# A hybrid attention layer on one core: attention scores issued one iteration sooner, and row maxima ahead of the output scaling on VectorE

## The chip, the core and the metric

One core of one Trainium2 chip runs the whole layer. The metric is device time of one execution in microseconds (us); three executions of the kernel before gave 499.07, 497.94 and 498.95 us, median 498.95 us. TensorE multiplies matrices into PSUM, VectorE and ScalarE work on PSUM and SBUF, GpSimd on SBUF alone, and SyncE issues most of the DMAs. Each engine works through its own queue in the written order, and engines wait for one another on semaphores.

## The reference, cut to what matters

A layer over 1024 tokens of width 1024. One input projection gives queries, keys and values of three attention branches and a gate path z. Branch a is sliding-window attention with 8 query heads, window 128 and a learned sink per head; branch b is dilated attention with 4 heads whose three dilations are merged by their softmax denominators; branch c attends 256 memory tokens with 4 heads. Each branch output is RMS-normalised, multiplied by a gain and by silu(z), all three are concatenated, projected with w_out, added to alpha*x and layer-normalised:

```python
p = jnp.exp(s - m[..., None])            # m: row maximum (with the sink in branch a)
o = jnp.einsum('nbhgqk,nbkhd->nbqhgd', (p / denom[..., None]).astype(v.dtype), vv)
y = y * g_branch[l] * jax.nn.silu(z)     # y: the three normalised branches
y = jnp.einsum('bse,ed->bsd', y, w_out[l])
x = layer_norm(DEEPNORM_ALPHA * x + y, ln_gain[l], ln_bias[l])
```

## The kernel before, in words

The first 179 us are projections. Every fp32 operand is split into a high and a low part, so a product takes three matmuls (high*high, high*low, low*high). Rotated queries and keys are spilled to HBM and read back in the layout that attention wants.

From then on the kernel runs `ITERATIONS` = 89 iterations of a software pipeline over 80 units (`UNITS`, ten for each block of 128 tokens). A unit is one head of branch b or two heads of a or c. All loops are unrolled; the order on every engine is the order in which the Python loops write it, and no planner reorders it. Iteration v holds:

- TensorE (lines 1075 to 1086): `score(v - 1)`, `transpose_probs(v - 2)`, one part of the filler, `transpose_y` where one is due, the rest of the filler, and `times_v(v - 3)`. The filler is large products that need nothing of attention: up to iteration 32 the gate products (lines 949 to 953, 925 to 930), from iteration 33 the output products of block after block (`out_products`, line 1061). The filler is what the other engines' work on a unit is to hide behind.
- VectorE (lines 1576 to 1623): `unit_out(v - 4)` (divides by the denominator, lines 1564 to 1570), `unit_max(v - 1)` (mask, row maximum and, for branch b of blocks 4 to 7, a merge of far keys, lines 1497 to 1548), `unit_sides(v - 2)` (line 1484), the gate multiplication (line 1466), the multiplication of turned branch outputs by the gate (line 1594), the sums of an output half with the residual and their statistics (lines 1609 and 1612), and in iterations 30 to 36 the low part of w_out (line 1618).
- ScalarE (lines 1241 to 1277): `unit_pt(v - 2)` copies turned probabilities out of PSUM (line 1220), `unit_exp(v - 1)` takes the exponentials (line 1205), then the sigmoid, RMS and LayerNorm steps of the iteration.
- SyncE (lines 758 to 778): queries of a unit into one of `QS` = 4 buffers, each load behind the scores that used the buffer last; further gate weights, output weights, residuals and stores.

The waits that matter here: `score(u)` and `transpose_probs(u - 2)` wait for the exponentials (`probs_ready`); `times_v(u)` waits until VectorE has scaled the outputs that stood in `o_ps` before (`o_done`, line 1002; the middle unit of a group of three that share the bank has no such wait, `pair_place`); `unit_out` waits for `times_v` (`pv_done`, line 1560); `unit_max` waits for the scores (`wide_full`); the sum of an output half waits for the last product of that half (`out_full`, line 1608). Scores rotate through three PSUM banks, transposes through two. The sums of halves stand in iterations `RES_AT`: of the first halves of blocks 0 to 6 in 39, 43, 50, 57, 64, 73 and 80, of the second halves in 40, 47, 54, 61, 69, 78 and 83.

Of the kernel before, what the change touches and what calls it, by code (L numbers as in the profile page):

```python
# [99 lines left out]
UNITS = units()  # L100
# [13 lines left out]
            7: (18, (18, 19, 19, 20)), 8: (22, (22, 23, 23, 24)), "g0": (26, (27, 27)), "g1": (27, (28, 28))}  # L114
QS = 4
QUERIES_AT = 28
GATES = 2 * FT
LAST_TILE_AT = 2 * GATE_ITERATIONS * (FT - 1)

# [39 lines left out]
def halves_at(v):  # L159
# [5 lines left out]
    if v in (LAST_TILE_AT + 3, LAST_TILE_AT + 4):  # L165
        return [v - LAST_TILE_AT - 3 + GATES - 2]
    return [n] if step == GATE_ITERATIONS - 1 and 0 <= n < GATES - 2 else []

# [68 lines left out]
def pair_place(u):  # L237

    if not far_tiles(u) and not (0 < u < len(UNITS) - 1 and far_tiles(u - 1) and far_tiles(u + 1)):
        return None  # L240
    place = u % UB - 1
    return place % 4 if place % 4 < 3 else None
# [7 lines left out]
def values_by(u):  # L250

    return u + 1 + {None: 0, 0: 2, 1: -1, 2: 0}[pair_place(u)]


def outs_at(v):

    u = v - 4
    if not 0 <= u < len(UNITS) or pair_place(u) == 0:
        return []
    return [u - 2, u] if pair_place(u) == 2 else [u]  # L260
# [86 lines left out]
def layer(nc, x, x_t, mem_t, w_qkv, w_gate, w_mem, b_in, sinks, g_branch, w_out, ln_gain, ln_bias,  # L347
# [4 lines left out]
    n_jobs, n_units = len(jobs), len(UNITS)  # L352

    with ExitStack() as ctx:
# [252 lines left out]
        def _(sp):  # L607
# [89 lines left out]
            def load_queries(u):  # L697

                i, g, heads = query_heads(u)
                n = heads.stop - heads.start  # L700
                if u >= QS:
                    sp.wait_ge(wide_full, scores_turn(u - QS) + 1)
                sp.wait_ge(*spills(query_job(u)))
                for twin in range(2):
                    if UNITS[u][0] == "c":
                        dst = q_pair[u % QS][twin * HD:(twin + 1) * HD, :, :]
                        src = q_spill[i, g, heads.start // 2].rearrange("(h d) t -> d h t", d=HD)
                        sp.dma_start(f32(dst), src).then_inc(q_in[u % QS], 16)
                        continue
                    for half in range(2):  # L710
                        row = twin * HD + half * HD // 2
                        dst = q_pair[u % QS][row:row + HD // 2, 0:n, :]
                        src = q_spill[i, g, half].rearrange("(h d) t -> d h t", d=HD // 2)[:, heads, :]
                        sp.dma_start(f32(dst), src).then_inc(q_in[u % QS], 16)

            for n in range(n_jobs):
# [11 lines left out]
                if before in plan.turned and kinds[jobs[before][0]][0] in ("mk", "kb"):  # L728
                    load_turned_keys(before)
                if n >= QUERIES_AT:  # L730
                    load_queries(n - QUERIES_AT)
            for u in range(n_jobs - QUERIES_AT, QS):
                load_queries(u)
# [22 lines left out]
                sp.dma_start(out[0, i * P:(i + 1) * P, :], res[i % 2][:, :]).then_inc(stored[i % 2], 16)  # L756

            for v in range(ITERATIONS + 3):
                if QS <= v + QS - 1 < n_units:
                    load_queries(v + QS - 1)  # L760
                if FAR_VALUES_AT <= v < FAR_VALUES_AT + CLASSES:
                    load_far_values(v - FAR_VALUES_AT)
                for f in range(2, FT):
                    if v == GATE_LOAD_AT[f]:
                        load_gate(f)
                for k in range(FT):
                    if v == WO_LOAD_AT[k]:
                        load_wo(k)
                if v == WO_LOAD_AT[FT - 1]:
                    sp.dma_start(gain[:, :], ln_gain[0].partition_broadcast(P)).then_inc(ln_in, 16)  # L770
                    sp.dma_start(bias[:, :], ln_bias[0].partition_broadcast(P)).then_inc(ln_in, 16)
                    load_residual(0)
                    load_residual(1)
                for i in range(NB):
                    if v == NORM_AT[i] + 2:
                        store(i)
                    if v == NORM_AT[i] + 3 and i + 2 < NB:
                        load_residual(i + 2)
# [5 lines left out]
        def _(pe):  # L784
# [197 lines left out]
            def transpose_probs(u):  # L982
                pe.wait_ge(probs_ready, u + 1)
                tiles = turn_tiles(u)
                for c, _ in plan.pt_chunks(u):
                    n, bank = bank_of(narrow, plan.narrow, ("probs", u, c))
                    if n >= 2:
                        pe.wait_ge(narrow_read[n % 2], n // 2)
                    for j, col in enumerate(tiles[4 * c:4 * c + 4]):
                        t = pe.transpose(bank[:, j * P:(j + 1) * P], prob[u % 2][:, col:col + P], ident[:, :])  # L990
                    t.then_inc(narrow_full, 1)
# [81 lines left out]

            filler(0, 0)
            for v in range(ITERATIONS):
                if 0 <= v - 1 < n_units:
                    score(v - 1)
                if 0 <= v - 2 < n_units:
                    transpose_probs(v - 2)
                if v:  # L1080
                    filler(v, 0)
                for i, j in stage_at(v, Y_AT):
                    transpose_y(i, j)
                filler(v, 1)
                if 0 <= v - 3 < n_units:
                    times_v(v - 3)
# [194 lines left out]
        def _(dve):  # L1281
# [292 lines left out]
            dve.wait_ge(negated, 3)  # L1574
            dve.wait_ge(mask_a_in, 48)
            for v in range(ITERATIONS):
                for u in outs_at(v):
                    unit_out(u)
                if 0 <= v - 1 < n_units:
                    unit_max(v - 1)  # L1580
                if 0 <= v - 2 < n_units and two_tiles(v - 2):
                    unit_sides(v - 2)
                for n in halves_at(v - 1):
                    half_silu(n)
                for i, j in stage_at(v, Y_AT):
                    n, bank = bank_of(narrow, plan.narrow, ("y", i, j))
                    dve.wait_ge(narrow_full, n + 1)
                    tiles = len(BRANCH_TILES[j])
                    z = zt[:, BRANCH_TILES[j][0]:BRANCH_TILES[j][-1] + 1, i * P:(i + 1) * P]
                    y = bank[:, 0:tiles * P].rearrange("p (f t) -> p f t", f=tiles)  # L1590
                    if j == 1:
                        z = z.rearrange("p f (m c) -> p f m c", c=CLASSES)
                        y = y.rearrange("p f (c m) -> p f m c", c=CLASSES)
                    dve.tensor_tensor(z, y, z, ALU.mult).then_inc(narrow_read[n % 2], 1)
                for i in stage_at(v, NORM_AT):
                    s = i % 2
                    if i == NB - 1:
                        continue
                    dve.wait_ge(ln_rstd_ready, i + 1)
                    dve.scalar_tensor_tensor(ln_shift[:, s:s + 1], moments[:, s, 0:1], -1.0, ln_rstd[:, s:s + 1],  # L1600
                                             ALU.mult, ALU.mult).then_inc(ln_shift_ready, 1)
                for half in range(2):
                    for i in stage_at(v, RES_AT[half]):
                        if i == NB - 1:
                            continue
                        cols = slice(half * HALF, (half + 1) * HALF)
                        dve.wait_ge(res_in[i % 2], 16 * (i // 2 + 1))
                        dve.wait_ge(out_full, 2 * i + half + 1)
                        dve.scalar_tensor_tensor(res[i % 2][:, cols], res[i % 2][:, cols], ALPHA, long_ps[half][:, :],
                                                 ALU.mult, ALU.add).then_inc(res_sum, 1)  # L1610
                        dve.wait_ge(res_sum, 2 * i + half + 1)
                        dve.bn_stats(stats[:, i % 2, half, :], res[i % 2][:, cols]).then_inc(ln_part, 1)
                for k in wo_tiles(v):
                    if k in WO_POOL:
                        dve.wait_ge(wo_rounded_pool, WO_POOL.index(k) + 1)
                    else:
                        dve.wait_ge(wo_rounded, k + 1 - sum(m < k for m in WO_POOL))
                    dve.scalar_tensor_tensor(wo_lo[:, k, :], wo_raw[:, k, :], g_col[:, k:k + 1], f32(wo_hi[:, k, :]),
                                             ALU.mult, ALU.subtract).then_inc(wo_split, 1)
                for i in stage_at(v, STATS_AT):  # L1620
                    if i < NB - 1:
                        dve.wait_ge(ln_part, 2 * i + 2)
                        dve.bn_aggr(moments[:, i % 2, :], stats[:, i % 2, :, :]).then_inc(ln_stats, 1)
# [140 lines left out]
```

## Time and profile before

| | us |
|---|---|
| median of 3 runs | 498.95 (497.94 to 499.07) |
| the profiled execution | 498.86 |
| its span, first to last instruction | 496.4 |
| TensorE matmul busy | 486.2 |
| TensorE weight loads busy | 430.7 |
| VectorE busy | 311.3 |
| ScalarE busy | 224.8 |
| GpSimd busy | 76.5 |

The profile is of one execution. Its times are from the start of the span, and the difference between 498.86 and 496.4 us lies around it. Matmul ends are modelled: one row of a 128x256 matmul says 280 ns, while the next one starts some 120 ns later. So a matmul's price is read from start to start. A row of the timeline may merge several instructions (x4 behind it says how many), and "[0.34 <-ACT prob L1205]" says that the engine was idle for 0.34 us before it, until the instruction named.

### The profile page before, as it was taken

How to read it: one execution, taken by the hardware profiler on the slowest of the kernel's cores; microseconds unless marked ns; L12 is line 12 of the kernel's file. 1: busy time of each engine (PE TensorE's matmuls, PEld its weight loads, DVE VectorE, ACT ScalarE, POOL GpSimd, SP SyncE). 2: the span in 40 equal slices, each digit the busy share in tenths (PEclk: the TensorE clock that was granted, in tenths of full speed). 3: DMA queues.
4: the chain of work that ended last, by engine and by line, in shares of the span. 5: the costliest groups of instructions: out<-in, count | busy, mean ns of one | idle time of the engine just before them, and what ended most of it. 6: DMA issues, size and time to landing. Idle time of an engine off the chain costs nothing.

```text
span 496.4 us, 8988 instructions
## 1 busy us (share of the span) xinstructions
PE 486.2 (98%) x3142; PEld 430.7 (87%) x3142; DVE 311.3 (63%) x893; ACT 224.8 (45%) x509; POOL 76.5 (15%) x54
## 2 busy tenths in 40 slices
PE   8999999999999999999999999999999999999994
PEld 7999987888889988888888888899888898888884
DVE  4868534466676953434534468976767968777734
ACT  5632202213121234564545669847374656454540
POOL 0000000000000000111011103223232323231424
PEclk9999999999999999999999999999999999999998
DMA  8975362437653344532331347723333334241022
GB/s 287 377 250 130 123 216 86 124 131 244 182 193 104 127 146 131 160 87 87 97 97 45 104 157 258 256 56 104 115 104 102 111 93 153 66 146 54 1 86 85
DMA packets 51835, 67.92 MB, mean 137 GB/s; under 512 B 9552, under 2 KB 41296, under 8 KB 51792
## 3 DMA queue, kind: packets, MB, share of 16 engines
q1 hardware_dynamic: 51216, 66.31, 42.6%
q10 hardware_dynamic: 576, 1.05, 0.6%
q8 instruction: 26, 0.43, 0.4%
q14 instruction: 17, 0.14, 0.1%
HBM read 51.31 MB, written 16.02 MB: 136 GB/s over the span
## 4 chain that ended last, share of the span: by engine, by line
PE 92%; DVE 3%; ACT 1%; DMA 1%; issue 1%; SPq 0%; DVEq 0%; ACTq 0%
PE long_ps L1061 16%; PE o_ps L1008 10%; PE narrow L990 5%; PE long_ps L950 5%; PE long_ps L952 5%; PE long_ps L951 5%; PE wide L978 4%; PE wide L979 4%; PE long_ps L879 3%; PE wide L879 3%; PE wide L881 3%; PE long_ps L881 3%; PE long_ps L880 3%; PE wide L880 3%; PE wide L852 2%; PE wide L851 2%
## 5 line engine op out<-in xcount | busy, mean ns | idle before, releaser
L1142 ACT ACTIVATE spill<-turn 128x512 fp32r<-128x512 f32 x21 | 13.3, 632 | 101.4 <-DVE turn L1382 70.1
L1658 POOL TENSOR_TENSOR g_lo<-g_raw,g_hi 128x1024 fp32r<-128x1024 f32 x6 | 14.3, 2386 | 267.9 <-ACT g_hi L1147 267.9
L1061 PE MATMUL long_ps<-wo_hi,y_hi 128*128 128x512 f32 (+1 forms) x128 | 52.1, 407 | 0.0
L1061 PE MATMUL long_ps<-wo_lo,y_hi 128*128 128x512 f32 (+1 forms) x128 | 51.5, 402 | 0.0
L1061 PE MATMUL long_ps<-wo_hi,y_lo 128*128 128x512 f32 (+1 forms) x128 | 50.9, 398 | 0.0
L950 PE MATMUL long_ps<-x_hi,g_hi 128*128 128x512 f32 x112 | 46.3, 413 | 0.0
L1220 ACT ACTIVATE prob_t<-narrow 128x512 f32<-128x512 f32 (+3 forms) x52 | 26.5, 509 | 42.9 <-PE narrow L990 42.7
L952 PE MATMUL long_ps<-x_hi,g_lo 128*128 128x512 f32 x112 | 44.0, 393 | 0.0
L951 PE MATMUL long_ps<-x_lo,g_hi 128*128 128x512 f32 x112 | 43.8, 391 | 0.0
L1674 POOL TENSOR_TENSOR y_lo<-zt,y_hi 128x256 fp32r<-128x256 f32 (+1 forms) x24 | 22.3, 927 | 111.3 <-ACT y_hi L1263 111.3
L990 PE MATMUL narrow<-ident,prob 128*128 128x128 f32 x224 | 38.2, 275 | 0.9 <-ACT prob L1205 0.8
L1205 ACT ACTIVATE prob<-prob,nb 128x384 f32<-128x384 f32 (+5 forms) x32 | 19.3, 603 | 35.9 <-DVE prob L1544 33.4
L1008 PEld LDWEIGHTS o_ps<-v_a,prob_t 128*128 128x128 f32 x240 | 31.7, 191 | 2.6
L1567 DVE RECIPROCAL rden<-o_ps 128x1 f32<-128x1 f32 (+1 forms) x48 | 7.9, 165 | 40.3 <-PE o_ps L1008 36.9
L1564 DVE TENSOR_TENSOR den_all<-o_ps,gap_exp 128x2 f32<-128x2 f32 x32 | 5.0, 155 | 43.2 <-PE o_ps L1008 43.2
L1008 PE MATMUL o_ps<-v_a,prob_t 128*128 128x66 f32 x240 | 30.2, 268 | 0.0
L990 PEld LDWEIGHTS narrow<-ident,prob 128*128 128x128 f32 x224 | 26.5, 140 | 3.7 <-ACT prob L1205 1.9
L1061 PEld LDWEIGHTS long_ps<-wo_hi,y_lo 128*128 128x128 f32 x128 | 24.2, 189 | 3.5
L1526 DVE CUSTOM_DVE_ANT_0 prob<-wide,mask_b 128x512 f32<-128x512 f32 (+3 forms) x48 | 25.3, 552 | 2.8 <-DMA q_spill<-spill 2.4
L1061 PEld LDWEIGHTS long_ps<-wo_hi,y_hi 128*128 128x128 f32 x128 | 24.2, 189 | 3.2
L1061 PEld LDWEIGHTS long_ps<-wo_lo,y_hi 128*128 128x128 f32 x128 | 24.2, 189 | 3.0
L1298 DVE TENSOR_TENSOR w_lo<-w_raw,w_hi 128x512 fp32r<-128x512 f32 x32 | 20.9, 686 | 9.4 <-ACT w_hi L1101 9.3
(206 smaller groups left out, 1402.5 us busy)
## 6 DMA issues: line engine op xcount, KB each, us to landing
q_spill<-spill SPq DMA_DIRECT2D x32, 256.0 KB, 2.5
q_pair<-q_spill SPq DMA_DIRECT2D x128, 64.0 KB, 2.0
w_raw<-in_w_qkv SPq DMA_DIRECT2D x12, 512.0 KB, 5.2
x_raw<-in_x_t SPq DMA_DIRECT2D x16, 256.0 KB, 8.0
g_raw<-in_w_gate SPq DMA_DIRECT2D x8, 512.0 KB, 4.0
q_pair<-q_spill SPq DMA_DIRECT2D x32, 128.0 KB, 2.9
q_pair<-q_spill SPq DMA_DIRECT2D x128, 32.0 KB, 1.8
wo_raw<-in_w_out SPq DMA_DIRECT2D x8, 512.0 KB, 4.5
```

Source lines behind the costliest of these rows:

```text
L879: pe.matmul(dst, w_hi[s][:, k, f], x_hi[:, k, cols], start=(k == 0), stop=False)
L880: pe.matmul(dst, w_hi[s][:, k, f], x_lo[:, k, cols], start=False, stop=False)
L881: mm = pe.matmul(dst, w_lo[s][:, k, f], x_hi[:, k, cols], start=False, stop=(k == KT - 1))
L950: pe.matmul(dst, g_hi[f % 2][:, k, :], x_hi[:, k, cols], start=(k == 0), stop=False)
L951: pe.matmul(dst, g_hi[f % 2][:, k, :], x_lo[:, k, cols], start=False, stop=False)
L952: mm = pe.matmul(dst, g_lo[f % 2][:, k, :], x_hi[:, k, cols], start=False, stop=(k == KT - 1))
L990: t = pe.transpose(bank[:, j * P:(j + 1) * P], prob[u % 2][:, col:col + P], ident[:, :])
L1008: mm = pe.matmul(o_ps[:, at_col:at_col + VW], prob_t[w][:, col % HALF:col % HALF + P], v_tile(u, t, hh), start=(t == mine[0][0] and place ...
L1061: mm = pe.matmul(out_bank[lo][:, 0:width], y, w[:, k, lo:lo + width], start=(k == 0 and p == 0), stop=(n in part_done))
L1220: act.activation(prob_t[w % 4][:, 0:size], bank[:, 0:size], ACT.Copy).then_inc(narrow_read[n % 2], 1)
L1526: ttr = dve.tensor_tensor_reduce(prob[s][:, to:to + hi - lo], bank[:, 0:hi - lo], mask_b[:, off + lo:off + hi], 1.0, -3e38, ALU.add, ALU.m ...
L1674: pool.tensor_tensor(y_lo[:, f, cols], zt[:, f, cols], f32(y_hi[:, i % QO, f, :]), ALU.subtract)\
```

## The change

A function `scores_at(v)` says which units' scores TensorE issues in iteration v. Up to iteration 7 it is unit v - 1 as before, in iteration 8 it is units 7 and 8, and from then on unit v. `EARLY` = 8 is that iteration. On TensorE the transposes of unit v - 2 now come ahead of the scores in each iteration. SyncE's loads of queries follow: behind the scores of unit u it issues the queries of unit u + 4, as before, in the iteration in which u is scored. On VectorE `unit_max(v - 1)` stands ahead of `unit_out(v - 4)`. Nothing else is moved: ScalarE's and GpSimd's orders, `RES_AT` and `times_v` stay.

```diff
+EARLY = 8
+def scores_at(v):
+    if v < EARLY:
+        return [v - 1] if v else []
+    return [u for u in ((v - 1, v) if v == EARLY else (v,)) if u < len(UNITS)]
@@ SyncE
-                if QS <= v + QS - 1 < n_units:
-                    load_queries(v + QS - 1)
+                for u in scores_at(v):
+                    if u + QS < n_units:
+                        load_queries(u + QS)
@@ TensorE
-                if 0 <= v - 1 < n_units:
-                    score(v - 1)
                 if 0 <= v - 2 < n_units:
                     transpose_probs(v - 2)
+                for u in scores_at(v):
+                    score(u)
@@ VectorE
+                if 0 <= v - 1 < n_units:
+                    unit_max(v - 1)
                 for u in outs_at(v):
                     unit_out(u)
-                if 0 <= v - 1 < n_units:
-                    unit_max(v - 1)
```

## Rows read from the trace of the kernel before

**Rows 1.** The page: span, and busy time with share of the span.
```profile
span 496.4 us, 8988 instructions
PE 486.2 (98%) x3142; PEld 430.7 (87%) x3142; DVE 311.3 (63%) x893; ACT 224.8 (45%) x509; POOL 76.5 (15%) x54
```
**Rows 2.** Waits: who waited for whom, us in total, times, longest.
```profile
DVE den_all L1564 <- PE o_ps L1008: 43.2, 26, 3.3
...
PEld narrow L990 <- ACT prob L1205: 1.9, 5, 0.5
```
**Rows 3.** Timeline, transposes without a wait, then two of eight with one.
```profile
388.33 0.28 PE L979 MATMUL wide<-k_a,q_pair 128*128 128x256 f32 x1
388.45 0.49 PE L990 MATMUL narrow<-ident,prob 128*128 128x128 f32 x3
...
363.51 0.28 PE L979 MATMUL wide<-k_c,q_pair 128*128 128x256 f32 x1
364.09 0.44 PE L990 MATMUL narrow<-ident,prob 128*128 128x128 f32 x2 [0.30 <-ACT prob L1205]
...
441.66 0.28 PE L979 MATMUL wide<-k_a,q_pair 128*128 128x256 f32 x1
442.27 0.66 PE L990 MATMUL narrow<-ident,prob 128*128 128x128 f32 x4 [0.34 <-ACT prob L1205]
```
**Rows 4.** Timeline of VectorE and ScalarE ahead of 442.27 us.
```profile
438.25 0.16 DVE L1564 TENSOR_TENSOR den_all<-o_ps,gap_exp 128x2 f32<-128x2 f32 x1 [1.31 <-PE o_ps L1008]
...
438.91 0.69 DVE L1526 CUSTOM_DVE_ANT_0 prob<-wide,mask_b 128x512 f32<-128x512 f32 x1
...
441.55 0.67 ACT L1205 ACTIVATE prob<-prob,nb 128x448 f32<-128x448 f32 x1 [4.05 <-DVE prob L1544]
```
**Rows 5.** Timeline, iterations 73 and 74, VectorE and TensorE.
```profile
443.23 0.39 PE L1061 MATMUL long_ps<-wo_hi,y_lo 128*128 128x512 f32 x1
...
443.73 0.69 DVE L1609 SCALAR_TENSOR_TENSOR res<-res,long_ps 128x512 f32<-128x512 f32 x1
...
445.06 0.14 DVE L1564 TENSOR_TENSOR den_all<-o_ps,gap_exp 128x2 f32<-128x2 f32 x1
...
445.65 0.68 DVE L1526 CUSTOM_DVE_ANT_0 prob<-wide,mask_b 128x512 f32<-128x512 f32 x1
...
447.81 0.56 PE L1008 MATMUL o_ps<-v_b,prob_t 128*128 128x66 f32 x4
...
448.10 0.68 DVE L1484 TENSOR_TENSOR prob_t<-narrow,sides 128x512 f32<-128x512 f32 x1
```
**Rows 6.** Timeline of the weight loads, iteration 74.
```profile
447.35 0.19 PEld L1061 LDWEIGHTS long_ps<-wo_lo,y_hi 128*128 128x128 f32 x1
447.58 0.64 PEld L1008 LDWEIGHTS o_ps<-v_b,prob_t 128*128 128x128 f32 x4
```
**Rows 7.** Timeline, iterations 57 and 58.
```profile
389.91 0.39 PE L1061 MATMUL long_ps<-wo_hi,y_lo 128*128 128x512 f32 x1
...
390.50 0.68 DVE L1609 SCALAR_TENSOR_TENSOR res<-res,long_ps 128x512 f32<-128x512 f32 x1
...
394.26 0.68 DVE L1484 TENSOR_TENSOR prob_t<-narrow,sides 128x512 f32<-128x512 f32 x1
...
394.47 0.55 PE L1008 MATMUL o_ps<-v_b,prob_t 128*128 128x66 f32 x4
```
**Rows 8.** Timeline, iterations 31 to 33.
```profile
300.80 0.42 DVE L1594 TENSOR_TENSOR zt<-narrow,zt 128x256 f32<-128x256 f32 x1 [1.26 <-PE narrow L1037]
...
308.37 1.00 PE L1008 MATMUL o_ps<-v_c,prob_t 128*128 128x66 f32 x8
...
308.65 0.74 DVE L1466 SCALAR_TENSOR_TENSOR zt<-long_ps,z_bias,gate_e 128x512 f32<-128x512 f32 x1
```
**Rows 9.** Busy time of each engine in stretches (windows).
```profile
300.00:318.40 18.40, 18.40 (x119) 16.18 (x118) 17.05 (x41) 17.01 (x40) 6.42 (x3) 1.00 0.85 287
...
182.00:470.00 288.00, 287.07 (x1871) 252.68 (x1869) 186.14 (x598) 168.97 (x419) 66.16 (x41) 1.00 0.38 114
```

## Prediction

> **What bounds the kernel now.** Read the busy times first: TensorE's matmuls fill 98% of a span of 496.4 us, VectorE 63% and ScalarE 45% [rows 1]. So TensorE sets the time, and the change can only give back time in which TensorE waits, or add some. Read the waits next: hardly anything stands on TensorE. In the attention part the one wait of size is that of the transposes for the exponentials, 1.9 us in 5 pieces on the weight loads [rows 2]. That view counts idle time after modelled ends and misses small waits, so read start to start. Where nothing is late, the first transpose starts 0.12 us behind the last score matmul (388.33 to 388.45). At 441.66 it starts 0.61 us behind it, at 363.51 0.58 us [rows 3]. Eight pairs after iteration 8 are longer than 0.12 us or close to it; the two shown are the longest, the others start 0.40, 0.30, 0.19, 0.17, 0.15 and 0.11 us behind (pairs of the same lines near 449.0, 381.6, 415.3, 429.3, 462.9 and 456.0 us). Their excess over 0.12 us is 1.56 us, and a transpose behind a wait also runs some 0.06 us longer in all (0.66 us for four at 442.27, where unhurried ones take 0.60): 8 x 0.06 = 0.5 us more. Together 2.0 us. This is all that an earlier score can win: a cap of 0.4% of the span.
>
> Why are they late? At the longest one VectorE stood idle for 1.31 us until TensorE had finished the values product of the iteration before, scaled the output, started the maximum at 438.91, and the exponential began at 441.55, right behind the end of the maximum, after ScalarE had been idle for 4.05 us [rows 4]. In that iteration VectorE waits first and works for long then. It waits 43.2 us in all at line 1564 alone [rows 2].
>
> **The change part by part.**
>
> *Scores sooner.* The same matmuls run, one iteration sooner; none is added or removed. A score of branch a or c is four 256-wide matmuls of 0.12 us start to start [rows 3], 0.47 us; one of branch b with two 512-wide chunks is four of 0.23 us, as the weight loads are spaced [rows 6], 0.93 us; of block 5 (512 and 256 columns) 0.70 us. Without waits TensorE then reaches each transpose at the same time as before (the score that stood ahead of it has moved, another has come in an iteration sooner), but filler and values product of iteration v come later by the score of unit v. I take the new neighbours (values product to transpose, score to filler) at no cost: the trace shows score to transpose at the ordinary 0.12 us. Bounds: from nothing to 0.02 us in each of 72 iterations, 1.4 us, and as much below nothing.
>
> *Maxima first.* VectorE's work is the same, permuted. The maximum now has its input an iteration ahead, so it fills the idle time that stood before the output, and the exponential moves up by that idle time plus the output's scaling: at 438.25 by 1.31 + 0.66 = 1.97 us [rows 4] against 0.55 us of lateness. At seven of the eight places the gain is of that kind (0.5 to 2.1 us against at most 0.3 us, or none idle but a backlog that the fill of earlier idle time has taken away). At 364.09 ScalarE was the late one, its exponential before having waited for VectorE; that one moves up about as far. I take all 2.0 us as removed; bounds 1.2 (the two at 364.09 and 449.00 stay, of 0.5 and 0.3 us) and 2.0.
>
> *What is late next: the scaled output.* `unit_out(v - 4)` now stands behind a maximum of up to 2.45 us (445.65 to 448.10), and the values product of iteration v waits for it. Mostly the maximum is done while VectorE would have waited. But where VectorE was held until late in iteration v - 1 by something that only TensorE's filler gives, it starts the maximum late and the output later still. Three such places stand in the trace.
>
> (a) Iteration 74, behind the sum of a half in 73. The sum starts at 443.73, 0.1 us behind the end of the product from 443.23 [rows 5]: it is tied to TensorE. From there the order is output (445.06), maximum (445.65), sides (448.10). With the order changed the output ends where the sides began. Against the course without the old wait (0.55 us), TensorE's product is later by the score of unit 73, 0.93 us: output done at 448.10 - 0.55 + 0.93 + 0.1 (its last write and the signal) = 448.6. TensorE's load for the values product was at 447.58 [rows 6], then at 447.58 - 0.55 + 0.47 = 447.5. New wait 1.1 us.
>
> (b) Iteration 58. The sum at 390.50 began 0.2 us behind the product's end (389.91 + 0.39), so of 0.70 us of score it gives 0.1 us back and shifts by 0.6: output done at 394.26 + 0.6 + 0.1 = 394.96 [rows 7]. The values product began at 394.47, its load 0.23 us sooner as in [rows 5, 6]: 394.24 + 0.47 = 394.71. New wait 0.25 us.
>
> (c) Iterations 32 to 35. VectorE waited 1.26 us for a transposed y, started at 300.80 and then had no idle time (17.05 of 18.40 us busy, the rest ahead of 300.80) [rows 8, 9]. That y now comes 0.46 us later. In iteration 33 the output ends where the gate multiplication started, 308.65 + 0.46 + 0.1 = 309.2; the load for the values product comes at 308.37 - 0.23 + 0.47 = 308.6. New wait 0.6 us, once: the outputs of the next two iterations are 0.5 to 0.6 us late by the same reckoning, which the shift covers.
>
> At the other sums of halves (43, 50, 64, 80) the next maximum is short, or the unit has no such wait, and there is 0.1 us or more to spare; in 47, 54, 61, 69 and 78 the half was finished an iteration before. Each of the three new waits is at least zero, if VectorE gains a lead that I don't see, and at most its whole maximum, some 1.2 + 0.6 + 0.6 us more in all (half of 2.45, 1.8 and 1.2 us).
>
> *Loads of queries.* Each still has four iterations between issue and use, some 13 us; nothing new waits. SyncE reaches its other loads of an iteration up to 0.5 us later, hidden by iterations of 3.4 us.
>
> *The tail.* Past iteration 80 there are no maxima and no scores to move; the end of the kernel is untouched.
>
> Sum: 498.86 us (the profiled execution, 0.09 us below the median shown) - 2.0 + 1.1 + 0.25 + 0.6 = 498.8; I give 498.9, since a wait or two of 0.1 us will stand that I have at zero.
>
> A rule weighed. The Trainium skill, Perfetto Trace Analysis, section Identifying the Most-Contended Engine, says that matmul busy time is a poor measure of TensorE's headroom and that the busy share of weight loads is to be read. From 182 to 470 us the loads are busy 252.68 of 288.00 us [rows 9], 35.3 us idle, where I find 2 us of waiting. By the rule there would be more to win than my cap. The trace speaks for the cap: a load of 0.19 us each 0.23 us leaves 0.04 us idle with nothing late [rows 6].
>
> **The rivals.**
> - *The lead suffices.* VectorE, no longer waiting 43.2 us for outputs, is ahead everywhere, and (a) to (c) don't arise: 498.86 - 2.0 = 496.9. For it: VectorE is idle for a third of its time. Against: in (a) and (c) it is tied to TensorE by a row. Chance 0.11.
> - *More than the cap.* TensorE gains at the loads too. If a tenth of the 35.3 us were waiting: 498.86 - 3.5 = 495.4. Chance 0.02.
> - *Slower: outputs late.* The lead does not carry from one iteration to the next, so that each long maximum of blocks 4 to 7 holds the output back. In the trace before, one such maximum already ends 0.5 us behind the load of its iteration's values product (448.10 against 447.58) [rows 5, 6]. Eight more iterations with a two-chunk unit at 0.4 us each are 3.2 us; with the sum above 498.8 + 3.2 = 502.0, with half of them 500.4. It decides once VectorE starts a maximum less than 0.6 us sooner than before. Chance 0.08.
> - *The change moves less than it says.* ScalarE copies turned probabilities ahead of each exponential, and for that it waits for TensorE's transposes, which have not moved. Then the old waits stay beside the new: 498.86 + 1.95 = 500.8. Against: ahead of the late exponentials stands a unit of branch a, whose probabilities VectorE copies, and ScalarE was idle 4.05 us [rows 4]. Chance 0.04.
>
> **How the numbers follow.** The swap of waits has 0.75, its own range 498.0 to 499.8. 0.3% of the time, about what a measurement of this kernel can tell from no change, is 1.5 us. Faster by more: nearly all of 0.11, the 0.02, and 0.01 of the swap, 0.14. Slower by more: 0.07 and 0.03 of the last two and 0.02 of the swap, 0.12. The rest, 0.74, is within. The range reaches to the first rival and to half of the third: 496.9 to 500.4.
>
> **What would show it.** The transposes (line 990) start 0.12 us or less behind what stands ahead of them, everywhere after iteration 8, and a new wait of TensorE appears at line 1008, on VectorE's output scaling (line 1570), some 2 us in all, the longest of about 1.1 us in iteration 74. VectorE's waits at lines 1564 and 1567 shrink. It is wrong if line 1008 never waits (then 496.9), if it waits in most iterations of blocks 4 to 7, or if line 990 still waits for line 1205.

## The result, and the profile after

The change made the kernel faster: median 495.36 us (493.80 to 496.57, five runs) against 498.11 us (497.10 to 499.07, five runs), a ratio of 0.9938 with the interval 0.9921 to 0.9956. By the ratio that is 3.1 us less, between 2.2 and 3.9; the two medians lie 2.75 us apart. The forecast was 498.9 us, and no change was called the likeliest; the time came out 1.5 us below the lower end of the range.

The page of after; rows of before in [rows 1].

```profile
span 491.5 us, 8988 instructions
PE 480.6 (98%) x3142; PEld 424.9 (86%) x3142; DVE 310.1 (63%) x893; ACT 222.4 (45%) x509; POOL 77.2 (16%) x54
```

The profiled execution took 493.8 us. Its span is 4.9 us shorter, but 1.67 us of that lies ahead of all that was changed: the first score begins at 179.12 us in before and at 177.45 in after. The part behind it accounts for 3.2 us, close to what the ratio says.

The waits, as in [rows 2]: who waited for whom, us in total, times, longest. On TensorE lines 1008, 990, 978 and 979 of before are 1017, 999, 987 and 988 here.

```profile
DVE den_all L1573 <- PE o_ps L1017: 31.4, 16, 2.8
...
PEld o_ps L1017 <- issue: 2.9, 5, 1.3
...
PE o_ps L1017 <- DVE qo L1579: 1.2, 2, 0.9
...
PEld narrow L999 <- ACT prob L1214: 0.8, 1, 0.8
```

The wait of the transposes for the exponentials stands once, at 181.2 us, ahead of `EARLY`; after that none is left of the eight. The new wait for VectorE's output scaling is there; the view gives one part of it to "issue", which is idle time for which it names nobody. Its largest piece, in iteration 74, answers to [rows 5, 6]:

```profile
443.14 0.15 DVE L1573 TENSOR_TENSOR den_all<-o_ps,gap_exp 128x2 f32<-128x2 f32 x1
...
443.52 0.29 DVE L1579 TENSOR_TENSOR qo<-o_ps,rden 128x128 f32<-128x128 f32 x1
443.73 0.68 DVE L1493 TENSOR_TENSOR prob_t<-narrow,sides 128x512 f32<-128x512 f32 x1
...
443.96 0.63 PE L1017 MATMUL o_ps<-v_b,prob_t 128*128 128x66 f32 x4 [0.87 <-DVE qo L1579]
```

So waits went and waits came, about as forecast. The gain is in neither. It is in the spacing of matmuls that wait for nothing. Iterations with the same work (eight value instructions, four score instructions, two transposes, then the gate product), first in before, then in after:

```profile
222.93 1.00 PE L1008 MATMUL o_ps<-v_c,prob_t 128*128 128x66 f32 x8
223.74 0.37 PE L978 MATMUL wide<-k_a,q_pair 128*128 128x256 f32 x1
...
224.30 0.38 PE L990 MATMUL narrow<-ident,prob 128*128 128x128 f32 x2
224.43 0.48 PE L950 MATMUL long_ps<-x_hi,g_hi 128*128 128x512 f32 x1
224.75 0.39 PE L951 MATMUL long_ps<-x_lo,g_hi 128*128 128x512 f32 x1
```

```profile
225.74 1.00 PE L1017 MATMUL o_ps<-v_c,prob_t 128*128 128x66 f32 x8
226.58 0.39 PE L999 MATMUL narrow<-ident,prob 128*128 128x128 f32 x2
226.72 0.36 PE L987 MATMUL wide<-k_a,q_pair 128*128 128x256 f32 x1
...
227.27 0.40 PE L959 MATMUL long_ps<-x_hi,g_hi 128*128 128x512 f32 x1
227.51 0.39 PE L960 MATMUL long_ps<-x_lo,g_hi 128*128 128x512 f32 x1
```

From the first value instruction to the second gate instruction it is 1.82 us in before (222.93 to 224.75) and 1.77 us in after (225.74 to 227.51), with no wait in either. What makes up this 0.05 us, the next table shows.

**Spacing by neighbours.** For every pair of neighbours on TensorE I took the distance from one modelled end to the next, and of each kind of pair the median, in ns. An fp32 product over values stands in the profile as two instructions with a weight load each (the four products above are x8); "values" is one of these.

| neighbours | before | after |
|---|---|---|
| product 128x512 to values | 57 | 57 |
| values to values | 112 | 112 |
| values to score 128x256 | 172 | none |
| values to score 128x512 | 285 | none |
| values to transpose | none | 114 |
| score 128x256 to transpose | 110 | none |
| transpose to score 128x256 | none | 119 |
| transpose to score 128x512 | none | 232 |
| transpose to product 128x512 | 232 | none |
| score 128x256 to product 128x512 | none | 234 |
| transpose to transpose | 109 | 109 |
| score 128x256 to score 128x256 | 118 | 118 |

Values behind a long product cost 57 ns, values behind values 112 ns. I read the 55 ns between them as the next weight load standing bare, which means that no matmul runs beside it: the one before it is too short to cover it. A score right behind values pays the same 54 ns (172 against 118), a transpose right behind values hardly 5 ns (114 against 109). I call this theory N, neighbours. Three seams of an iteration, which are the places where one kind of matmul follows another, cost 172 + 110 + 232 = 514 ns in before and 114 + 119 + 234 = 467 in after, 47 ns less. With wider scores it is 45 to 50 ns less, with 128-wide ones 20. In before a score stands right behind values in 77 places, since TensorE's order is changed in all iterations and not only from `EARLY` on. Summed over them by width, the seams save 3.4 us, nearly all of the 3.7 us that the next table finds.

It is not the values as such. The 128-wide scores of branch b, which are as short, do the same: 59 ns behind a long product (in e6), 111 ns behind each other, and a product behind one takes 284 ns (in after). A transpose behind one takes 134 ns, so it isn't always nearly free.

**Work and waits.** The stretch from the first score's end to TensorE's last, split in two: "waits" is what a pair takes beyond the usual spacing of its kind (pieces over 25 ns, the small far-key products left out), "work" the rest. All in us.

| kernel | total | waits | work | ratio to before, interval |
|---|---|---|---|---|
| before | 310.45 | 2.38 | 308.07 | 1 |
| after | 307.26 | 2.91 | 304.35 | 0.9938 (0.9921 to 0.9956) |
| e1 scores first | 310.38 | 2.37 | 308.01 | 0.9984 (0.9971 to 0.9996) |
| e2 transposes first | 316.41 | 11.71 | 304.70 | 1.0104 (1.0087 to 1.0121) |
| e3 outputs first | 316.06 | 11.83 | 304.23 | 1.0097 (1.0081 to 1.0112) |
| e4 halves later | 306.46 | 2.12 | 304.34 | 0.9919 (0.9900 to 0.9938) |
| e5 maxima only | 330.54 | 22.40 | 308.10 | 1.0371 (1.0338 to 1.0403) |
| e6 values mid | 314.21 | 5.84 | 308.37 | 1.0073 (1.0048 to 1.0098) |
| e7 woven | 304.66 | 5.38 | 299.28 | 0.9874 (0.9848 to 0.9899) |
| e8 woven, halves later | 302.97 | 3.68 | 299.29 | 0.9839 (0.9814 to 0.9865) |
| e9 woven, sides first | 303.47 | 4.20 | 299.27 | 0.9857 (0.9842 to 0.9873) |
| e10 after again | 308.60 | 4.19 | 304.41 | 0.9954 (0.9940 to 0.9967) |

After has 3.7 us less work and 0.5 us more waits than before. In e2 the usual spacing from far keys to transposes is itself stretched by waits; counted as in after, another 0.4 us of its work would be waits.

### The profile page after: what moved, and what is told of

It is laid out like the page before. It is cut to its first block, busy times and chain, and to the rows that moved or that the text cites. A ratio compares the mean times of both kernels' runs of the same rounds, so it can differ in the third digit from the quotient of the medians.

```text
span 491.5 us, 8988 instructions
## 1 busy us (share of the span) xinstructions
PE 480.6 (98%) x3142; PEld 424.9 (86%) x3142; DVE 310.1 (63%) x893; ACT 222.4 (45%) x509; POOL 77.2 (16%) x54
## 4 chain that ended last, share of the span: by engine, by line
PE 92%; DVE 4%; DMA 1%; issue 1%; ACT 0%; SPq 0%; DVEq 0%; ACTq 0%
PE long_ps L1070 17%; PE o_ps L1017 11%; PE narrow L999 5%; PE long_ps L959 5%; PE long_ps L960 5%; PE long_ps L961 5%; PE wide L988 4%; PE wide L987 4%; PE wide L890 3%; PE long_ps L890 3%; PE long_ps L888 3%; PE long_ps L889 3%; PE wide L889 3%; PE wide L888 3%; PE wide L872 2%; PE wide L860 2%
## 5 line engine op out<-in xcount | busy, mean ns | idle before, releaser
L1070 PE MATMUL long_ps<-wo_hi,y_hi 128*128 128x512 f32 (+1 forms) x128 | 50.0, 391 | 0.0
L1070 PE MATMUL long_ps<-wo_hi,y_lo 128*128 128x512 f32 (+1 forms) x128 | 49.9, 390 | 0.0
L959 PE MATMUL long_ps<-x_hi,g_hi 128*128 128x512 f32 x112 | 44.3, 395 | 0.0
L888 PE MATMUL long_ps<-x_hi,w_hi 128*128 128x512 f32 x64 | 25.0, 390 | 1.0 <-DVE turn L1368 1.0
L1017 PEld LDWEIGHTS o_ps<-v_b,prob_t 128*128 128x128 f32 x152 | 21.6, 190 | 4.3 <-issue 1.9
```

Source lines behind the costliest of these rows:

```text
L888: pe.matmul(dst, w_hi[s][:, k, f], x_hi[:, k, cols], start=(k == 0), stop=False)
L959: pe.matmul(dst, g_hi[f % 2][:, k, :], x_hi[:, k, cols], start=(k == 0), stop=False)
L1017: mm = pe.matmul(o_ps[:, at_col:at_col + VW], prob_t[w][:, col % HALF:col % HALF + P], v_tile(u, t, hh), start=(t == mine[0][0] and place ...
L1070: mm = pe.matmul(out_bank[lo][:, 0:width], y, w[:, k, lo:lo + width], start=(k == 0 and p == 0), stop=(n in part_done))
```

## The experiments

**e1: after, with the scores ahead of the transposes again.**

```diff
-                if 0 <= v - 2 < n_units:
-                    transpose_probs(v - 2)
                 for u in scores_at(v):
                     score(u)
+                if 0 <= v - 2 < n_units:
+                    transpose_probs(v - 2)
```

> The kernel after with one exchange on TensorE: in each iteration the scores of unit v stand ahead of the transposes of unit v - 2 (as they did before), scores still an iteration sooner, VectorE's maxima still first. Theory N (neighbours): the kernel after is faster because behind a values product of 57 ns the weight load of a score is exposed (before: 172 ns from the end of a values product to the end of a 256-wide score matmul that lasts 118 ns), and that of a transpose is not (after: 114 ns, against 109 from transpose to transpose). The exchange brings some 50 ns back in each of 72 iterations, 3.4 us: ratio to the kernel before 0.999 to 1.001, and 172 ns again. TensorE's waits stay as in the kernel after, 1.9 us at line 1017. Theory W (waits): the gain is in when scores, maxima and exponentials run; the exchange leaves all of that, so the ratio stays 0.994.

The ratio is 0.9984, a little more gain than N had given room for. The rows decide: values to score is back at 172 ns (288 for the wide ones), the work is back at 308.0 us, and the same iteration takes 1.82 us again (227.76 to 229.58).

```profile
227.76 1.00 PE L1017 MATMUL o_ps<-v_c,prob_t 128*128 128x66 f32 x8
228.57 0.36 PE L987 MATMUL wide<-k_a,q_pair 128*128 128x256 f32 x1
...
229.13 0.38 PE L999 MATMUL narrow<-ident,prob 128*128 128x128 f32 x2
229.27 0.47 PE L959 MATMUL long_ps<-x_hi,g_hi 128*128 128x512 f32 x1
229.58 0.39 PE L960 MATMUL long_ps<-x_lo,g_hi 128*128 128x512 f32 x1
```

Earlier scores and maxima first are both still in this kernel. So they alone bring almost nothing; the order on TensorE brings the 3.7 us.

**e2: before, with nothing changed but the transposes ahead of the scores.**

```diff
-                if 0 <= v - 1 < n_units:
-                    score(v - 1)
                 if 0 <= v - 2 < n_units:
                     transpose_probs(v - 2)
+                if 0 <= v - 1 < n_units:
+                    score(v - 1)
```

> The kernel before with one exchange on TensorE: transposes of unit v - 2 ahead of the scores of unit v - 1; scores not sooner, VectorE as before. Theory N: values product to transpose 114 ns and transpose to score 119 ns as in the kernel after, 3.4 us less of TensorE work; but the transposes come 0.5 us sooner and the maxima 0.1 to 0.4 us later, so the wait of the transposes for the exponentials grows from 2.0 us to 5 to 8 us: ratio 0.999 to 1.006. Theory W: no gain from the order, the grown waits alone: ratio 1.007 to 1.014.

The work falls by 3.4 us (3.8 with the far keys counted as in after), as N says, but the kernel is 1% slower: 11.7 us of waits, more than the 5 to 8 expected, since a transpose now comes a score sooner and its exponential does not.

```profile
PE narrow L990 <- ACT prob L1205: 8.1, 13, 1.1
```

The saving at the loads can be had without the earlier scores. It is then given back three times over in waits.

**e3: after, with VectorE's outputs ahead of the maxima again.**

```diff
-                if 0 <= v - 1 < n_units:
-                    unit_max(v - 1)
                 for u in outs_at(v):
                     unit_out(u)
+                if 0 <= v - 1 < n_units:
+                    unit_max(v - 1)
```

> The kernel after with VectorE's old order, output scaling ahead of the maxima; TensorE's order as in the kernel after. Theory N: the 3.4 us of neighbours stay; the waits of the values products (1.9 us) go and waits of the transposes for exponentials of 1 to 2.5 us come back: ratio 0.992 to 0.996. Theory W (the maxima ahead are what gained): ratio 0.998 to 1.001.

A miss: I had not expected much waiting, and it has 11.8 us. The work stays at 304.2 us. With the score an iteration sooner but the maximum at its old place on VectorE, the transposes wait for the exponentials as long as in e2.

```profile
PE narrow L999 <- ACT prob L1214: 8.1, 13, 1.3
```

**e4: after, with the sums of the first output halves of blocks 1 to 6 an iteration later.**

```diff
+RES_AT[0] = {i: v + (0 < i < NB - 1) for i, v in RES_AT[0].items()}
```

> The kernel after with the sums of the first output halves of blocks 1 to 6 one iteration later (44, 51, 58, 65, 74, 81). The waits of the values products in iterations 58 (0.2 us) and 74 (1.1 us) come from a sum that ties VectorE to TensorE's filler; without it they go and 0.6 us at iterations 32 and 33 stays: 1.3 us less than the kernel after, ratio 0.990 to 0.993. Rival: the sum then stands between other maxima and outputs and as much is waited elsewhere: ratio 0.994.

Waits fall by 0.8 us in the trace (1.3 expected), and the ratio is 0.9919, whose interval overlaps that of after. The waits in iterations 58 and 74 are gone, with the 0.15 us behind each, which fits my reading of places (a) and (b), where a sum of a half holds VectorE in the iteration before. About half of it is waited elsewhere, as the rival had it: 0.58 us for outputs at 417.95 us and 0.26 us at a score at 318.68.

**e5: before, with maxima first and nothing else.**

```diff
-                for u in outs_at(v):
-                    unit_out(u)
                 if 0 <= v - 1 < n_units:
                     unit_max(v - 1)
+                for u in outs_at(v):
+                    unit_out(u)
```

> The kernel before with VectorE's maxima ahead of the output scaling and nothing else changed. Scores come in the same iteration, so a maximum still waits for them and the output waits behind it. Theory N: TensorE's neighbours are those of before (values product to score 172 ns), so no 3.4 us; the waits of the transposes for exponentials shrink, those of the values products at line 1008 grow to about 2 us: ratio 0.998 to 1.003. Rival W (maxima first is what gains): 0.994.

A miss in size: 3.7% slower. VectorE now waits for the score of the same iteration with the outputs queued behind the maximum, and the values products wait for those.

```profile
PE o_ps L1008 <- DVE qo L1570: 11.8, 19, 1.6
```

```profile
DVE prob L1526 <- PE wide L979: 53.6, 27, 3.5
```

In before the same line reads:

```profile
DVE prob L1526 <- PE wide L979: 0.2, 1, 0.2
```

**e6: before, with the values product ahead of the second part of the filler.** It parts values and score without any other order of score and transpose.

```diff
-                filler(v, 1)
                 if 0 <= v - 3 < n_units:
                     times_v(v - 3)
+                filler(v, 1)
```

> The kernel before with the values product of an iteration ahead of the second part of the filler instead of behind it. Theory N: the exposed load moves with it: values product to the 512-wide filler 286 ns instead of 231, filler to score 118 ns instead of 172; TensorE's work is that of before within 0.5 us. Outputs can be scaled sooner, so some of the 2.0 us of transposes' waits go, and values products may wait for outputs: ratio 0.995 to 1.002. Rival S (something of scores behind values products costs, such as their PSUM banks or their queries, not the load behind a short matmul): values product to filler costs 231, the score no more than 118, and 3.4 us are gained: 0.988 to 0.994.

The bare load moves along with the values product: values to output product takes 284 ns and values to gate product 287, against 231 and 230 behind their own kind; product to score takes 117. The work is that of before, 308.4 us. So it is not something special about scores, and not their queries: a product with a full load right behind values pays for it as well. The ratio is above my range, for waits of 5.8 us that I had not foreseen.

```profile
225.16 1.00 PE L1008 MATMUL o_ps<-v_c,prob_t 128*128 128x66 f32 x8
225.97 0.48 PE L950 MATMUL long_ps<-x_hi,g_hi 128*128 128x512 f32 x1
226.28 0.39 PE L951 MATMUL long_ps<-x_lo,g_hi 128*128 128x512 f32 x1
```

**e7: after, with the transposes woven between the value products.** If a transpose covers the load behind it, one between two value products should save another 55 ns. The transposes of unit v - 1 go one by one between the value products of unit v - 3, at the end of iteration v; 131 of 224 then stand ahead of one.

```diff
+                        if left < len(turns):
+                            turns.pop(0)()
+                        left -= 1
                         w = plan.pt[u, col // HALF] % 4
...
-                if 0 <= v - 2 < n_units:
-                    transpose_probs(v - 2)
...
+                turns = transposes_of(v - 1) if 0 <= v - 1 < n_units else []
                 if 0 <= v - 3 < n_units:
-                    times_v(v - 3)
+                    times_v(v - 3, turns)
+                for turn_one in turns:
+                    turn_one()
```

> The kernel after with the transposes of unit v - 1 woven between the values-product matmuls of unit v - 3 (the last transpose at the very end of them). Theory N: a transpose takes 109 ns and hides the 112 ns load of the values matmul behind it, whose own 57 ns hide the short load of the next transpose: transpose to values matmul 57 to 60 ns, values matmul to transpose 114 ns, instead of 112 and 109. 131 of 224 transposes stand ahead of a values matmul: 131 x 50 ns = 6.5 us less TensorE work. The transposes come up to 0.4 us sooner, which adds waits for exponentials of 0.5 to 3 us: ratio 0.981 to 0.989. Rival S: neighbours other than scores cost nothing, 0.994 to 1.000 with the added waits.

Transpose to values takes 60 ns, values to transpose 115. Work falls by 5.1 us below that of after (6.5 expected), waits rise by 2.5 us, and the ratio is 0.9874. I had overlooked that 20 of the 131 stand right behind a long product, which would have covered the load of the value instruction anyway. The other 111 turn 112 + 109 ns into 115 + 60, 46 ns less each: 5.1 us. The stretch with the same instructions as above now takes 1.70 us (227.31 to 229.01).

```profile
227.31 0.78 PE L1030 MATMUL o_ps<-v_c,prob_t 128*128 128x66 f32 x6
227.93 0.28 PE L1003 MATMUL narrow<-ident,prob 128*128 128x128 f32 x1
228.04 0.34 PE L1030 MATMUL o_ps<-v_c,prob_t 128*128 128x66 f32 x2
228.21 0.28 PE L1003 MATMUL narrow<-ident,prob 128*128 128x128 f32 x1
...
228.79 0.39 PE L959 MATMUL long_ps<-x_hi,g_hi 128*128 128x512 f32 x1
229.01 0.39 PE L960 MATMUL long_ps<-x_lo,g_hi 128*128 128x512 f32 x1
```

**e8: e7 and e4 together.**

> The woven kernel with the sums of the first output halves of blocks 1 to 6 one iteration later besides. Theory N: 0.5 to 1.3 us below the woven kernel, ratio 0.979 to 0.987. Rival S: as the woven kernel by S, less that.

The lowest ratio of the study, though its interval overlaps those of e7 and e9: median 491.10 us, ratio 0.9839, 8 us below before and faster than after by more than the intervals. Of the 3.7 us of waits left, 2.1 are at three places, of 0.29, 1.19 and 0.65 us. The last two are put down to VectorE's work on turned probabilities:

```profile
PE narrow L1004 <- DVE prob_t L1508: 1.5, 2, 1.0
```

**e9: e8, with the multiplication by the sides ahead of the outputs on VectorE.** It was to remove those three.

```diff
-                for u in outs_at(v):
-                    unit_out(u)
                 if 0 <= v - 2 < n_units and two_tiles(v - 2):
                     unit_sides(v - 2)
+                for u in outs_at(v):
+                    unit_out(u)
```

> The woven kernel with later halves, and on VectorE the masking of turned probabilities (unit_sides) ahead of the output scaling. In the woven kernel with later halves TensorE still waits 2.1 us in three places for that masking (at 381.6, 415.6 and 447.2 us), since it reads the PSUM bank that the next transposes need. Ahead of the outputs it is done 0.6 us sooner: 1 to 2 us less if the outputs, 0.6 us later, are not waited for; ratio 0.980 to 0.984. Rival: the values products then wait for outputs by as much, 0.984 to 0.987.

It did not: they stand at 0.40, 1.15 and 0.62 us, and one of 0.58 us came at 310.57. The ratio is in the rival's range, but neither mechanism came about. For the two long waits the rows show why. Here is the first of them, in e8 and then in e9:

```profile
414.57 0.29 DVE L1594 TENSOR_TENSOR qo<-o_ps,rden 128x128 f32<-128x128 f32 x1
414.78 0.68 DVE L1508 TENSOR_TENSOR prob_t<-narrow,sides 128x512 f32<-128x512 f32 x1
...
415.61 0.30 PE L1004 MATMUL narrow<-ident,prob 128*128 128x128 f32 x1 [1.00 <-DVE prob_t L1508]
```

```profile
415.68 0.68 DVE L1508 TENSOR_TENSOR prob_t<-narrow,sides 128x512 f32<-128x512 f32 x1
...
416.66 0.29 DVE L1594 TENSOR_TENSOR qo<-o_ps,rden 128x128 f32<-128x128 f32 x1
...
417.05 0.30 PE L1004 MATMUL narrow<-ident,prob 128*128 128x128 f32 x1 [0.95 <-DVE qo L1594]
```

The woven transpose stands behind the two waits with which `times_v` begins, one for the sides and one for the outputs scaled (lines 1017 and 1022). So it needs both, whichever comes last: it starts 0.15 us behind the end of the sides in e8 and 0.10 us behind the end of the output scaling in e9. An exchange of the two on VectorE moves neither end of the pair. The short wait, 0.40 us at 383.08, is put down to the exponential, whose place in the order is the same in both.

**e10: the changed kernel once more, beside e9.**

> The kernel after once more, beside the one above on the same chip: ratio 0.992 to 0.996 if the gain is of the kernel and not of the first chip's executions. Theory N: in the profile values product to transpose 114 ns and about 3.7 us less TensorE work than in the kernel before, as in the first profile.

The gain comes again: 0.9954 (0.9940 to 0.9967), somewhat less than the first time, with intervals that overlap. The work is 304.4 us, the same to 0.1 us. The waits are 1.3 us longer, 1.0 of it a score that waited for its queries:

```profile
321.05 0.50 PE L987 MATMUL wide<-k_b,q_pair 128*128 128x512 f32 x1 [0.74 <-DMA q_pair<-q_spill]
```

## Why the prediction was wrong, step by step

- **TensorE sets the time.** Right: in every kernel of the table, the total of work and waits on TensorE moves as the time does, to within 1.6 us (e5: 20.1 us more by the table, 18.5 by the ratio; all others within 1 us).
- **Neighbours at no cost, bounds 1.4 us both ways.** This is the step that failed, and in the term of the sum: it is worth -3.7 us, more than twice its bound. I priced the moved matmuls by 0.12 and 0.23 us start to start, taken from inside runs of equal matmuls, and looked at one seam of the old order alone, score to transpose, which is ordinary at 110 ns. The seam that vanishes is values to score, with 172 ns for 118. It can be read in the trace of before, as can 112 ns of spacing for value instructions that take 57 ns behind a product. My bound of 0.02 us for each iteration came from no row. The seam's excess of 0.054 us would have given 3.9 us with my 72 iterations and 4.2 with the 77 places in which TensorE's order really changes; 0.047 us is what is left of it once the new seams are paid.
- **A cap of 0.4%: only waits can be won.** Wrong for the same reason. "Busy" on TensorE holds time in which it loads weights with no matmul beside it.
- **The start of the sum, 498.86 us.** The median of five executions of before is 498.11, so 0.75 us of the 3.5 us between forecast and time lie there; this would not have brought the time into the range.
- **The old waits of the transposes, 2.0 us, go.** Right: from iteration 8 on none is left. That ScalarE's copies would hold the exponentials back did not come true.
- **New waits for outputs: 1.1 us in iteration 74, 0.25 in 58, 0.6 around 33.** Right in mechanism, place and size: 1.11 us at 443.96, 0.22 at 390.88, and 0.12 at 302.89 with 0.55 at 306.57. To these come 0.15 us twice at the transposes behind them, about what I had allowed. The shrinking of VectorE's waits was right as well (31.4 us for 43.2).
- **Queries hide.** Right in the profile of after; e3 and e10 show that they can be late once in an execution, by 0.6 and 1.0 us in spacing. From 300 to 318 us of after the DMA engines are 92% busy (the last three columns are TensorE's clock, the DMA share and GB/s):

```profile
300.00:318.00 18.00, 17.69 (x118) 15.41 (x117) 17.45 (x42) 16.54 (x40) 6.43 (x3) 1.00 0.92 299
```

- **The tail is untouched.** Right: from TensorE's last matmul to the end it is 6.5 us in both. The 1.67 us that the profiled span is shorter ahead of the first score are no part of the gain.
- **The rival "more than the cap".** It had a chance of 0.02, and its 495.4 us is what was measured. It was right that the gain is at the loads; that its number fits is luck, since the tenth in it was a guess and it leaves the new waits out. I argued against it from [rows 6], where a load of 0.19 us starts each 0.23 us. That pair stands beside 512-wide products, where the load is covered, and says nothing of the seams. Rows of loads overlap (values loads start 0.11 us apart and are 0.19 us long), so their busy share says neither how much is idle nor how much is bare.

The seams explain the work; the waits are a separate account, and it is there that the rest of the change earns its place. The new TensorE order by itself costs 9.3 us of waits (e2). With earlier scores and the old order on VectorE it still costs 9.5 us (e3), maxima first without earlier scores costs 20 us (e5), and with both the cost is 0.5 us. So none of the four selections that were run is worth having by itself (between 0.2% faster in e1 and 3.7% slower in e5), and together the parts are faster. The new TensorE order with maxima first but no earlier scores, and earlier scores by themselves, were not run.

The Trainium skill, Perfetto Trace Analysis, section Identifying the Most-Contended Engine, had pointed to the weight loads as the place to look for headroom, and the 3.7 us were found there. The Trainium skill, TensorE: Matmul & The Clock Gate, section LDWEIGHTS, gives a load's time as its columns divided by 1.2, in ns; an estimate by it is 107 ns for 128 columns. The spacing agrees, with 112 ns from values to values, while the rows of these loads last 0.19 us each and overlap.

## What to carry to other kernels

Price a move on TensorE by its seams, not by its matmuls: list the spacing of each kind of neighbours in the trace of before, and compare each pair's spacing with that of the same matmul behind a long one. In this kernel short matmuls left the next load bare; what helped was a transpose behind them, or transposes woven between them. Then check what the new order asks of the other engines, since 3.7 us of saving can sit beside 9 us of new waits.

## What the hardware showed that I had not expected

- A value instruction (128x66, fp32) takes 57 ns behind a long product and 112 ns behind another of its kind: by my reading, half of the time is then loading.
- The load of a transpose costs less behind values: it leaves 5 ns bare where a score's leaves 54. Its row lasts 0.14 us at most places (two that overlap make the 0.26 below) where other 128x128 loads last 0.19. Right behind a values load, in after and e7 alike, it lasts 0.20 us as well, but starts only 0.06 us behind that load's start, where the next values load starts 0.11 behind. Why that is so no run here shows.

```profile
226.47 0.26 PEld L999 LDWEIGHTS narrow<-ident,prob 128*128 128x128 f32 x2
226.69 0.19 PEld L987 LDWEIGHTS wide<-k_a,q_pair 128*128 128x128 f32 x1
```

- A transpose (109 ns) covers a full load behind it: transpose to values takes 60 ns in e7, and the 111 that stand between two value instructions save 46 ns each.
- The first row behind short matmuls starts early and lasts long (0.36 us for 0.28 at 226.72, and the next starts 0.20 us later in place of 0.12). One start to the next is misleading there; a whole stretch, or modelled end to end, is not.
